# Hybrid decoder step: attention front in another order, page numbers kept in registers

### What does this kernel compute?

```python
proj = h @ w_in                                   # 1024 -> 2608: q | kv(6 x 256) | gates(48)
q  = rope(proj[..., :1024]);  kv = proj[..., 1024:2560]
gates = sigmoid(proj[..., 2560:])                 # 3 per head
past_cmp = caches['cmp'][j][page_table]           # 8 pages of 128 rows per sequence, keys and values
past_sel = caches['sel'][j][page_table]
ck, cv = compress(k_cmp), compress(v_cmp)         # blocks of 32 rows -> 1 row
p_c = masked_softmax(q @ ck);   o_c = p_c @ cv
imp = sum of p_c over a head group, folded to blocks of 64
idx = top_k(imp + bonus, 8)                       # selected blocks
o_s = softmax(q @ k_sel[idx]) @ v_sel[idx]
o_w = softmax(q @ k_win) @ v_win                  # window of 512
o = g0 * o_c + g1 * o_s + g2 * o_w
y = o @ w_out
```

### Which lines change?

It reorders stages 2 to 5 on PE, DVE and ACT, and changes how SP gets page numbers.

- **Page numbers.** SP loads the eight page numbers of a tile ahead of the wait for the slot, and keeps them in registers. A tile of values of the selected cache loads none: it takes the registers of its keys.
- **Projection.** The order of the column tiles becomes 0, 1, 2, 3, gates, 4; between tile 3 and the gates PE turns the four raw tiles (through banks 6 and 7), which ACT copies out. DVE rotates q (`rope(0, 2)`) after column tile 1, and the keys (`rope(1, 5)`) after column tile 4.
- **Front.** The 64 compressing matmuls follow column tile 4 at once; the wait for `s_kv_stored` moves behind them, to `turn_keys(0)`. Sample scores come ahead of the prompt's compressed scores. DVE does the prompt's two compressed softmaxes as one. `turn_keys(0)` moves from behind the prompt loop to ahead of it.
- **Ranking.** The second half of the sample softmax, the importance and the ranking move into the prompt loop: `select(i)` runs one piece at the end of DVE's steps 0, 4 and 5 to 11.

```diff
-        for ct in range(5):
+        for ct in range(4):
             pair(A["w_nsa_in"][0], ct * 512)
         stream.append([(0, 128, quarter(A["w_nsa_in"][0], 0, 2560, 8, 48), 8)])
+        pair(A["w_nsa_in"][0], 4 * 512)
...
+            page = {}
             for n, ent in enumerate(stream):
...
+                if isinstance(ent, tuple) and ent[0] == "page":
+                    _, kind, b, kv = ent
+                    src = A["cache_cmp_kv"] if kind == "cmp" else A["cache_sel_kv"]
+                    if kind == "cmp" or kv == 0:
+                        page[b] = [sp.value_load(pgt[0:1, b * 8 + j:b * 8 + j + 1], min_val=0, max_val=src.shape[1] - 1)
+                                   for j in range(8)]
                 if n >= RING:
                     sp.wait_ge(*freed[n - RING])
                 if isinstance(ent, tuple) and ent[0] == "page":
-                    _, kind, b, kv = ent
-                    src = A["cache_cmp_kv"] if kind == "cmp" else A["cache_sel_kv"]
                     for j in range(8):
-                        pg = sp.value_load(pgt[0:1, b * 8 + j:b * 8 + j + 1], min_val=0, max_val=src.shape[1] - 1)
-                        sp.dma_start(pages(n)[:, j, :], src[0, bass.ds(pg, 1), :, kv].rearrange("o r g d -> (o r) (g d)")
+                        sp.dma_start(pages(n)[:, j, :], src[0, bass.ds(page[b][j], 1), :, kv].rearrange("o r g d -> (o r) (g d)")
...
-            cols = [128 * i for i in range(8)] + [1536, 1664, 2048, 2176, 1024, 1152, 1280, 1408]
-            pe.wait_ge(s_rope_done, 6)
...
-            pe.wait_ge(s_kv_stored, 1)
+            for ct in range(4):
+                project(ct)
+            pe.wait_ge(s_ck_ready, 1)
+            pe.wait_ge(s_proj_dve, 3)
+            pe.wait_ge(s_proj_act, 3)
+            for i, c0 in enumerate((1024, 1152, 1280, 1408)):
+                if i >= 2:
+                    pe.wait_ge(s_raw_taken, i - 1)
...
+            project(4)
+
+            pe.wait_ge(s_raw_taken, 4)
             for kv in range(2):
...
+            cols = [128 * i for i in range(8)] + [1536, 1664, 2048, 2176]
...
+            pe.wait_ge(s_kv_stored, 1)
+            turn_keys(0)
+            copied()
+            pe.wait_ge(s_cprob_ready, 1)
...
+                if i == 3:
+                    pe.wait_ge(s_cprobs, 1)
+                    mm(ps[:, 7, 0:128], C("headsum"), PcG.rearrange("p t n -> p (t n)"), 0, 1).then_inc(s_importance, 1)
...
-            turn_keys(0)
             for tau in range(4):
                 copied()
```

On DVE, the new function that the prompt loop calls at the end of each step:

```diff
+            def select(i):
+                if i == 0:
+                    v.wait_ge(s_sc_exp, 1)
+                    link(v.tensor_reduce(sm4, PcG, AX, ALU.add))
...
+                if i == 4:
+                    v.wait_ge(s_importance, 1)
...
+                if 5 <= i < 9:
+                    t = i - 5
...
+                    v.tensor_tensor(rank[:, 0, t], si_, sj_, ALU.is_gt)
+                    link(v.tensor_tensor(rank[:, 1, t], si_, sj_, ALU.is_equal))
+                    link(v.tensor_tensor(rank[:, 1, t], rank[:, 1, t], C("before").rearrange("p (j i) -> p j i", j=17), ALU.mult))
+                if i == 9:
+                    link(v.tensor_tensor(rf[0], rf[0], rf[1], ALU.add))
+                if i == 10:
+                    link(v.tensor_reduce(sn, rf[0], AX, ALU.add))
...
+                select(i)
```

More of the change, by code:

```diff
@@ L693, in _, with project @@
                         scale_shift(0)
-            for ct in range(5):
+            def project(ct):
                 a.wait_ge(s_proj_done, ct + 1)
@@ L741, in _ @@
             a.wait_ge(s_pv_done, 32)
[L743 to L755, removed]
             for tau in range(4):
@@ L1043, in _ @@
                     v.wait_ge(s_rope_done, 3 * grp + t + 1)
+            project(0)
+            project(1)
+            rope(0, 2)
+            for ct in range(2, 5):
+                project(ct)
+            rope(1, 5)
             v.wait_ge(s_gate_exp, 3)
@@ L1098, in _ @@
-            link(v.tensor_tensor(score, score, C("bonus").unsqueeze(1).to_broadcast([128, 4, 17]), ALU.add))
-            for t in range(4):
-                si_ = score[:, t].unsqueeze(1).to_broadcast([128, 17, 17])
-                sj_ = score[:, t].unsqueeze(2).to_broadcast([128, 17, 17])
-                v.tensor_tensor(rank[:, 0, t], si_, sj_, ALU.is_gt)
-                ins = v.tensor_tensor(rank[:, 1, t], si_, sj_, ALU.is_equal)
-            link(ins)
-            bf = C("before").rearrange("p (j i) -> p j i", j=17)
@@ L1116, in _ @@
[L1116 to L1132 removed]
+            v.wait_ge(s_cscore_exp, 1)
@@ L1133, in _ @@
+            for t in range(2):
+                s16 = ScP[:, t, :].rearrange("p (h n) -> p h n", h=16)
+                ins = v.tensor_tensor(s16, s16, cm[:, t].unsqueeze(1).to_broadcast([128, 16, 8]), ALU.mult)
+            link(ins)
+            link(v.tensor_reduce(smc, s32, AX, ALU.add))
+            link(v.tensor_scalar_max(smc, smc, 1e-30))
+            link(v.reciprocal(smc, smc))
+            for t in range(2):
                 gv = vP[:, t, 512:560].rearrange("p (g k r b) -> p g k r b", g=2, k=2, r=4)
@@ L1594, in _, with project @@
             pe.wait_ge(s_mod_ready, 2)
-            for ct in range(6):
-                n = T_NSA + 2 * ct
-                last = ct == 5
+            def project(ct):
+                n = T_NSA + 2 * ct + (ct == 4)
                 wait_tile(pe, n)
-                if not last:
-                    wait_tile(pe, n + 1)
+                wait_tile(pe, n + 1)
                 if ct == 1:
@@ L1607, in _ @@
                     for kc in range(8):
-                        if last:
-                            rhs, out = slot(n, 8)[:, kc, :], ps[0:m, 3 + t, 0:48]
-                        else:
-                            rhs, out = slot(n + kc // 4)[:, kc % 4, :], ps[0:m, 3 * (ct % 2) + t, :]
-                        ins = mm(out, hT[:, kc, t0:t0 + m], rhs, kc, 8)
-                        if t == 2 and kc == 3 and not last:
+                        ins = mm(ps[0:m, 3 * (ct % 2) + t, :], hT[:, kc, t0:t0 + m], slot(n + kc // 4)[:, kc % 4, :], kc, 8)
+                        if t == 2 and kc == 3:
                             ins.then_inc(s_pe_read, 1)
@@ L1714, in _ @@
             pe.wait_ge(s_o_taken, 16)
-            def turn_keys(tau):
-                for i in range(3):
-                    n = tile_k[tau] + i
-                    wait_tile(pe, n)
-                    for q in range(4):
-                        bk = bank_free()
-                        for j in range(4):
-                            page, gp = (4 * (q % 2) + j, q // 2) if i < 2 else (4 * (q // 2) + j, q % 2)
-                            ins = pe.transpose(ps[:, bk, 128 * j:128 * j + 128],
-                                               pages(n)[:, page, 128 * gp:128 * gp + 128], ident)
-                        ins.then_inc(s_bank_turned, 1)
-                    pe.wait_ge(s_bank_turned, jb[0])
-                    pe.sem_inc(s_pe_read, 1)
             def turn_out(tau):
```

232 lines of the change are left out of this document (134 added, 98 removed).

### What does the profiler show before the change?

One profiled execution on the slowest core, in us unless ns is written; L12 is line 12 of the kernel. 1 busy time (PEld: TensorE's weight loads), 2 busy tenths in 40 slices (PEclk: granted clock), 3 DMA queues, 4 the chain that ended last, 5 costly groups with the idle time before them and its releaser, 6 DMA issues.

```text
span 2284.6 us, 31300 instructions
## 1 busy us (share of the span) xinstructions
PE 2035.1 (89%) x10715; PEld 1611.5 (71%) x10715; DVE 1529.8 (67%) x2051; ACT 1178.2 (52%) x1333; POOL 14.9 (1%) x26
## 2 busy tenths in 40 slices
PE   5888899869747899997977999999999999999994
PEld 3555543735535799997965878888888878788883
DVE  6656510267522544445567989898989989898984
ACT  3545400124310333333226778777778877777771
POOL 0000000100000000000000000000000000000000
PEclk9999999557978999998987999999999999999996
DMA  9788722200357665443415999999999999999970
GB/s 280 258 285 291 258 74 69 77 0 1 117 168 197 242 210 166 165 166 110 141 56 206 360 349 341 347 346 348 352 347 353 361 337 345 355 340 345 344 286 23
DMA packets 262794, 537.68 MB, mean 235 GB/s; under 512 B 14876, under 2 KB 56068, under 8 KB 262438
## 3 DMA queue, kind: packets, MB, share of 16 engines
q1 hardware_dynamic: 258514, 520.34, 65.1%
q0 software_dynamic: 1984, 13.45, 1.7%
q10 hardware_dynamic: 2196, 2.61, 0.4%
HBM read 533.32 MB, written 11.35 MB: 238 GB/s over the span
## 4 chain that ended last, share of the span: by engine, by line
PE 77%; DVE 7%; SPq 5%; issue 4%; ACT 2%; DMA 2%; POOL 0%; DVEq 0%; ACTq 0%; PEldq 0%; POOLq 0%
PE ps L1478 14%; PE ps L2023 13%; PE ps L1988 8%; PE ps L1990 8%; PE ps L1989 8%; PE ps L1829 5%; PE ps L1831 5%; PE ps L1830 5%; SPq L520 2%; SPq L521 2%; PE ps L1936 1%; DVE alo L874 1%; PE ps L1709 1%; DMA ring<-in_w_ada 1%; PE ps L1972 1%
## 5 line engine op out<-in xcount | busy, mean ns | idle before, releaser
L1420 DVE TENSOR_TENSOR wlo<-ring,whi 128x1024 fp32r<-128x1024 f32 x672 | 796.9, 1220 | 84.6 <-ACT whi L825 59.1
L825 ACT ACTIVATE whi<-ring 128x1024 fp32r<-128x1024 f32 x672 | 706.7, 1061 | 211.3 <-PE ps L1990 131.1
L1988 PE MATMUL ps<-whi,XTh 128*128 128x512 f32 x896 | 355.3, 397 | 4.4 <-DVE wlo L1420 4.4
L1990 PE MATMUL ps<-whi,XTl 128*128 128x512 f32 x896 | 350.6, 391 | 0.0
L1989 PE MATMUL ps<-wlo,XTh 128*128 128x512 f32 x896 | 350.3, 391 | 0.0
L1988 PEld LDWEIGHTS ps<-whi,XTh 128*128 128x128 f32 x896 | 168.8, 188 | 37.5 <-issue 4.8
L1990 PEld LDWEIGHTS ps<-whi,XTl 128*128 128x128 f32 x896 | 168.7, 188 | 36.6
L1989 PEld LDWEIGHTS ps<-wlo,XTh 128*128 128x128 f32 x896 | 169.0, 189 | 32.1
L1239 DVE TENSOR_TENSOR flo<-ring,fhi 128x2048 fp32r<-128x2048 f32 x42 | 96.2, 2291 | 138.0 <-ACT fhi L633 138.0
L633 ACT ACTIVATE fhi<-ring 128x2048 fp32r<-128x2048 f32 x42 | 80.4, 1914 | 174.7 <-PE ps L1831 174.7
L874 DVE TENSOR_TENSOR alo<-ring,ahi 128x2048 fp32r<-128x2048 f32 x48 | 109.4, 2281 | 76.8 <-ACT ahi L626 76.7
(11 more groups left out here) (332 smaller groups left out, 3141.8 us busy)
## 6 DMA issues: line engine op xcount, KB each, us to landing
ring<-in_w_moe_gu SPq DMA_DIRECT2D x224, 1024.0 KB, 6.6
ring<-in_w_moe_down SPq DMA_DIRECT2D x112, 1024.0 KB, 7.0
ring<-in_w_ada SPq DMA_DIRECT2D x48, 1024.0 KB, 8.3
ring<-in_w_ff_gu SPq DMA_DIRECT2D x28, 1024.0 KB, 5.4
ring<-in_cache_cmp_kv SPq DMA_DIRECT2D x128, 128.0 KB, 4.2
ring<-in_cache_sel_kv SPq DMA_DIRECT2D x128, 128.0 KB, 2.1
ring<-in_w_ff_down SPq DMA_DIRECT2D x14, 1024.0 KB, 5.1
ring<-in_w_conv_in SPq DMA_DIRECT2D x12, 1024.0 KB, 5.1
```

Of the source, the lines that this page charges most:

```text
L825: a.activation(whi[:, i % SPLIT, c0:c0 + HALF], ring[:, (T_MOE + i) % RING, c0:c0 + HALF], ACT.Copy).then_inc(s_split_hi, 1)
L1420: v.tensor_tensor(wlo[:, i % SPLIT, c0:c0 + HALF], ring[:, (T_MOE + i) % RING, c0:c0 + HALF], whi[:, i % SPLIT, c0:c0 + HALF].bitcast(F32) ...
L1988: pe.matmul(out, XTh[:, kc, :], hi, start=kc == 0, stop=False)
L1990: ins = pe.matmul(out, XTl[:, kc, :], hi, start=False, stop=kc == 7)
```

### How fast was the old version?

| | us |
|---|---|
| median of 3 runs | 2287.47 (2285.99 to 2290.71) |
| the profiled execution's own time | 2286.44 |
| its span, first to last instruction | 2284.6 |
| PE busy | 2035.1 |
| DVE busy | 1529.8 |
| ACT busy | 1178.2 |

### What did the forecast say?

It took SP's one-by-one page issuing to bound the sample loop and the front's own order to bound the front; -14 + 2.5 + 2 - 16 + 2 - 7.5 - 27 = -58 from 2286.44 gave 2228 us, range 2190 to 2254.

### What happened to the run time?

Change in run time: -2.7%.

The changed kernel takes **2226.82 us** (median of 4 runs, 2225.40 to 2228.11) against 2288.49 us for the kernel before on the same chip: a ratio of 0.9731, interval 0.9714 to 0.9748. The forecast was 2228. The profiled execution took 2225.4 us, with a span of 2223.4 where it was 2284.6: 61.2 us less.

The account below looks back on a forecast made before the run.

Parts of the forecast that it names:

- Modulation, -14: Modulation: page numbers loaded ahead of the slot's wait send weight tiles out earlier and cut PE's idle; -14 us (0 to -28).
- idles under 1 us: Modulation, sign of being right: PE idles under 1 us ahead of the first matmul behind the page tiles.
- Projection, +4.5: Projection: raw-tile transposes moved ahead of the gates cost +2.5 us; column tile 4 starting at 1.2 GHz costs +2.
- the slower rival: Clock falls in the raw transposes and stays down to the sample loop's end: about +71 us, 2299; chance 0.03.
- Front, -16: Front, from the end of column tile 4 to the loop's first score: 79.1 us becomes 62.8, turn_keys(0) included.
- Prompt loop, +2: Prompt loop: 8.4 us of ranking on DVE comes in, cut over steps 4 to 11; +2 us (0 to +9).
- the ranking overdrawing DVE: Prompt loop: ranking pieces of 1.3 to 1.4 us exceed DVE's spare 1.14 us per head a little, for six heads.
- `turn_keys(0)`, -7.5 behind the loop and +7.5 in the front: turn_keys(0) leaves the sample loop's start, -7.5 us, and arrives in the front, 7.5 us counted in full.
- Sample loop, -27: Sample loop: SP no longer sets the pace; four steps of 23.8 us plus 2 give 97 us, from 124.2.
- the lower clock 2 us: Sample loop: 2 us added to the four steps for matmuls at the lower clock.
- the raised clock: Rival: clock stays up through the front, speeding front and the prompt loop's first half; about -28 us, 2200; chance 0.15.
- That SP's time was not what the steps waited for: Rival: modulation gives nothing, sample loop gives 12; 2257 us, or 2242 to 2243 with one; chance 0.2 for either or both.

Follow-up runs that it names:

- order-alone run: The changed kernel with page numbers loaded as before, one load right before each DMA, behind the slot's wait, for values too: 2255.8 us.
- fill runs: The changed kernel plus matmuls of which nothing is used, set in two waits of a sample step where PE idles (the fills): 2215.5 us.
- the page part alone: The kernel before with only the page-number part (loads ahead of the slot's wait, kept for values), order of the front untouched: 2246.8 us.
- rank_ahead: The changed kernel with the whole ranking, importance matmul and sample softmax's rest ahead of the prompt loop again: 2233.2 us.
- out_later: The changed kernel with DVE's output copies of a sample step moved behind the next step's key copies: 2219.0 us.
- three: The changed kernel with 32 compressing matmuls inside column tile 4, DVE's output copies later, and turn_keys(0) behind the prompt loop: 2213.3 us.
- the last kernel: The changed kernel with 32 compressing matmuls inside column tile 4, the sample loop's fills, and one fill a head in prompt-loop steps 6 to 17: 2204.1 us.
- the changed kernel's second execution: The changed kernel itself, unaltered, run once more: 2225.4 us.

### Why was the prediction right?

The large terms were right in mechanism. That the median comes within 1.2 us of the forecast is in part luck: the sample loop gave 4 us less than its term, and stages that are not in the sum gave 4.9. Of the 61.2 us, step by step against the sum:

- **Modulation, -14**: -12.3 in this execution, -11.7 to -18.6 over all with the same loads. Right on average. What I said would show it, idles under 1 us, did not come: waits of 1.98 and 3.70 us stay (compare), since the weight tiles go out earlier and still land late at times: ahead of the second, ACT waits 4.66 us for a DMA of `w_ada` (at 242.27).

```profile
189.06 0.48 PE L1561 MATMUL ps<-ahi,csHL 128*18 128x512 f32 x1 [1.98 <-DVE alo L885]
...
246.73 0.40 PE L1561 MATMUL ps<-ahi,csHL 128*18 128x512 f32 x1 [3.70 <-DVE alo L885]
```

- **Projection, +4.5**: +1.5. The raw transposes took 1.4 us, and the clock did not fall in them or the gates, so the slower rival lost its ground.
- **Front, -16**: -17.7. The parts held: thin matmuls 24.6 (24), transposes 10.4 (10.1), the rest with `turn_keys(0)` 26.6 (28.7).
- **Prompt loop, +2**: +2.7, but not for the reason given. The step that failed is the ranking overdrawing DVE: the heads of steps 4 to 11 take 2.81 and 3.24 us, two in 6.05 as before, and with the same ranking the loop took 102.4 us in the order-alone run, against 102.2 before. At 1.2 GHz PE is slow enough to hide it whole. What differs is mostly one head early in the second half, 4.95 us in place of 2.85, at the lower clock; the same head took 2.66 in the order-alone and fill runs with the same loop. So that +2 came out is luck.
- **`turn_keys(0)`, -7.5 behind the loop and +7.5 in the front**: as counted; its move gains nothing.
- **Sample loop, -27**: -23.0, 101.2 us in place of 97. The mechanism, SP's issuing, is shown by the page part alone. Mis-sized are two terms of the steps left over. I gave the lower clock 2 us; the fills show about 10, and that the 23.8 us of the first step before, taken as full speed, already held work at the lower clock (22.6 with the fills). And I took that first step as the pattern, which has no output of a step before it to copy: 1.26 us in each of the later three. Against both stands the last step, which turns no keys.
- **Not in the sum**: the output projection, -2.8. Its first half took 18.59 us at a clock of 0.73 in its first 10 us, behind a wait for a DMA of 2.72 us; now 15.79. It took 17.48 in `rank_ahead`, `out_later` and `three`, with no such wait, so how much of the 2.8 is the page part's is open. The other stages behind it give 2.1, which is within their scatter.

Of the rivals, the raised clock did not come by itself: the 64 thin matmuls ran 24 us with PE busy throughout at a mean clock of 0.56. But the lever it spoke of is real, as the last kernel shows. That SP's time was not what the steps waited for is refuted by the page part alone (S 124.2 to 104.3, P 290.7 to 272.1).

### What carries over to other kernels?

Count what a queue's engine spends on each transfer between a slot's release and the issue, and move ahead of the wait whatever doesn't depend on it; that, with the numbers kept in registers, gave two thirds of this gain by itself. An order of work that removes idle time also decides at which clock the next stage starts, so cost a stage by rows at the clock it will have, and look for thin work that can be set between dense work. Where a step's chain through other engines leaves PE idle, useless dense matmuls in that idle can be worth more than a shorter chain; try them, with a look at what else waits.

### What did the runs show of the hardware that I had not expected?

- **A busy PE can be at the low clock.** The compressing matmuls of 16 columns keep PE busy 24.00 of 24.00 us at 0.56, and with 32 of them set between matmuls of 512 columns it stays at 1.00 for 29 us. The Trainium skill, page "TensorE: Matmul & The Clock Gate", section "What's actually happening", says that the gate goes by how busy PE has been; by the profile's busy time that does not hold here, and the measurement decides. (The profile models when a matmul ends, so its busy time is not time at PE's peak.) The window of the changed kernel:

```profile
391.00:415.00 24.00, 24.00 (x127) 24.00 (x127) 8.70 (x50) 0.43 (x1) 7.28 (x13) 0.56 0.42 139
```

- **Short idles cost time behind them too, but not each time.** Filling idles of 2.8 to 4.1 us took 10 us out of a loop of 101. The page "TensorE: Matmul & The Clock Gate" of the Trainium skill, section "HAM oscillation — how this bites in real kernels", tells of a kernel that is throttled anew at each wait for a DMA and pays in every tile. The waits here are for DVE, and this trace agrees in part: the 16 transposes behind them took 3.3 to 3.4 us in the first two steps, and 1.97 with the fills, but also 1.97 behind the same wait in the first step of the changed kernel's second execution (PE's timeline):

```profile
563.60 1.97 PE L1723 MATMUL ps<-con,ring 128*128 128x128 f32 x16 [2.79 <-DVE work L890]
```

- **The same code starts the projection up to 7 us apart** (272.1 to 278.9), and the first sample step, whose code is the same, took 23.8, 25.2 and 27.5 us in three executions. A single profile of such a stage says less than its digits.
